# A two-direction recurrence with a separate instruction order for each direction, and an output stage whose last four tiles use PSUM banks of their own

### What does this kernel compute?

```python
def hgrn2_forget(z, lb_logits, layer):
    ...
    f = lb + (1.0 - lb) * jax.nn.sigmoid(z)
    return jnp.log(f), 1.0 - f
...
    # hgrn2_chunk_scan, for each chunk of tokens and each head
    b = jnp.cumsum(gc, axis=2)
    o_inter = jnp.einsum('bhtd,bhde->bhte', qc * jnp.exp(b), S)
    a = jnp.einsum('bhtd,bhtsd,bhsd->bhts', qc, jnp.exp(diff), kc)
    o_intra = jnp.einsum('bhts,bhse->bhte', a, vc)
    S = jnp.exp(b_last) * S + jnp.einsum('bhsd,bhse->bhde', kc * jnp.exp(b_last - b), vc)
...
    o_h = (o_fwd + o_bwd).transpose(0, 2, 1, 3)
    o_h = o_h * lax.rsqrt(jnp.mean(jnp.square(o_h), axis=-1, keepdims=True) + RMS_EPS)
    o_h = o_h.reshape(B, T, D_HG) * hg_norm_gain.astype(jnp.float32)
    o_h = o_h.astype(x.dtype) * jax.nn.silu(g_h)

    y = jnp.einsum('bte,ed->btd', jnp.concatenate([o_a, o_h], axis=-1), w_out) + b_out
    r = (DEEPNORM_ALPHA * x + y).astype(jnp.float32)
    # then the layer norm of r over its 1,024 features, times ln_gain, plus ln_bias
```

### What was edited?

The loop over n is split by direction on TensorE, ScalarE and VectorE, with another order in each. ScalarE starts an iteration with the gate of unit n+2 and takes the decay of unit n+1 after it; the gate's first two results share one buffer, and the two decay exponentials change buffers, the key's first. The running totals of the scan get a column of their own for each chunk, so the copy of the carry is gone. The RMS norm's scale and the output gate are added as logarithms on VectorE (`addlog`) and go through one exponential. The residual of one tile is one VectorE instruction for both halves, and the negated mean times scale moves from VectorE to ScalarE (`moments`). The backward state products use another PSUM bank. Tiles 12 to 15 come after the loop: 12, 13 and 14 accumulate 7 of their 8 products in six banks before the last unit's output, and their gain runs on VectorE rather than GpSimd.

```diff
-    BKV, BY1 = PV[0][:, 0, :], PV[0][:, 1, :]
+    BY = PV[0]
     BT, BA = PV[1][:, 0, :], PV[1][:, 1, :]
     BV, BO = PR[0][:, :], PR[1][:, :]
+
+
+    def by(k, half):
+        return BY[:, half, :] if k < 13 else ((BZ, BT), (BV, BO), (BQ, BA))[k - 13][half]
+
+    def bkv(n):
+        return PV[0][:, 0, :] if n < 20 else BV
...
+            def yhalf(k, half, cs, first, last):
+                t = (3 - k // 4) * 512 + (k % 4) * 128
                 w = W[4] if half == 0 else W[1]
...
+                out = by(k, half)
+                if first:
+                    e.matmul(out, lhsT=ONES16[0:1, :], rhs=BO16[0:1, half * 512:half * 512 + 512], start=True, stop=False)
+                for c in cs:
+                    lhs = OA[:, c, t:t + 128] if c < 4 else OH[(k // 4) % 2][:, c - 4, (k % 4) * 128:(k % 4) * 128 + 128]
+                    ins = e.matmul(out, lhsT=lhs, rhs=w[:, c, :], start=False, stop=last and c == cs[-1])
+                return ins
...
+            for n in range(-2, 20):
+                z, o = n + 2, n - 1
+                zblk(z)
+                if n >= 0:
+                    tmat(n)
+                    vblk(4 + n)
+                else:
+                    vblk(2 * n + 4)
+                    vblk(2 * n + 5)
+                if o >= 0 and unit(o)[3]:
+                    omat(o)
+                if z < 20 and unit(z)[3]:
+                    qhblk(z)
+                if n >= 0:
+                    kvmat(n)
+
+            for n in range(20, 41):
                 z, o, k = n + 2, n - 1, n - 29
...
+                bo = 20 <= o < 40 and unit(o)[3]
                 if z < 40:
                     zblk(z)
...
+                if n < 40:
+                    tmat(n)
+                if o < 40 and unit(o)[3]:
+                    omat(o)
+                if bo:
+                    ghblk(o)
+                if n < 40:
                     kvmat(n)
...
+                if bo:
                     ssmat(o)
                 if 0 <= k < 16:
...
+                    ytile(k)
+
+            e.wait_ge(S["voh"], 15)
+            for k in range(12, 15):
+                if k == 12:
+                    e.wait_ge(S["vr"], 12)
+                elif k == 13:
+                    e.wait_ge(S["ae"], 40)
+                    e.wait_ge(S["aket"], 40)
+                else:
+                    e.wait_ge(S["vst"], 160)
+                    e.wait_ge(S["vo"], 16)
+                for half in range(2):
+                    yhalf(k, half, range(7), True, False)
+            e.wait_ge(S["voh"], 16)
+            for k in range(12, 15):
+                yhalf(k, 0, (7,), False, True)
+                yhalf(k, 1, (7,), False, True).then_inc(S["pY"], 1)
+            e.wait_ge(S["vgt2"], 16)
+            e.wait_ge(S["alns"], 16)
+            yhalf(15, 0, range(8), True, True)
+            yhalf(15, 1, range(8), True, True).then_inc(S["pY"], 1)
...
+            def fgate(z):
+                d, g, h, local = unit(z)
+                x = X[z % 2][:, 1:513]
+                e.wait_ge(S["pz"], z + 1)
+                if z >= 2:
+                    e.wait_ge(S["vke"], z - 1)
+                e.activation(out=x, in_=BZ, func=AF.Exp, scale=-1.0, bias=dc(D_NZ + 4 * d + h)).then_inc(S["ae"], 1)
+                e.wait_ge(S["ae"], z + 1)
+                e.activation(out=x, in_=x, func=AF.Ln, bias=dc(D_ONE)).then_inc(S["al1"], 1)
+                e.wait_ge(S["al1"], z + 1)
+                e.activation(out=SIG[z % 2][:, :], in_=x, func=AF.Exp, scale=-1.0).then_inc(S["asg"], 1)
+                e.wait_ge(S["asg"], z + 1)
+                e.activation(out=x, in_=SIG[z % 2][:, :], func=AF.Ln, scale=dc(D_OML + 4 * d + h), bias=dc(D_LB + 4 * d + h)).then_inc(S["alf"], 1)
...
+            def decay(u):
+                d, g, h, local = unit(u)
+                e.wait_ge(S["vsu"], u + 1)
+                e.activation(out=X[u % 2][:, 1:513], in_=Y1[u % 2][:, :], func=AF.Exp, scale=-1.0 if d == 0 else 1.0).then_inc(S["akx"], 1)
+                if local:
+                    e.wait_ge(S["akx"], u + 1)
+                    e.activation(out=Y1[u % 2][:, :], in_=Y1[u % 2][:, :], func=AF.Exp, scale=1.0 if d == 0 else -1.0).then_inc(S["aqx"], 1)
...
+            def meansq(o):
+                x = loc(o) - 16
+                e.wait_ge(S["pSS"], x)
+                e.activation(out=RS[:, :], in_=BA, func=AF.Ln, scale=1.0 / 128.0, bias=dc(D_RE)).then_inc(S["alns"], 1)
+
+            def oscale(o):
+                x = loc(o) - 16
+                e.wait_ge(S["vad"], x)
+                e.activation(out=GE[o % 2][:, :], in_=GE[o % 2][:, :], func=AF.Exp, scale=-1.0).then_inc(S["ags"], 1)
+
+            def moments(k):
+                v = MV[k % 2]
+                e.wait_ge(S["vag"], k + 1)
+                e.activation(out=v[:, 14:15], in_=v[:, 13:14], func=AF.Ln, bias=dc(D_LE)).then_inc(S["alnv"], 1)
+                e.activation(out=v[:, 16:17], in_=v[:, 12:13], func=AF.Identity, scale=-1.0).then_inc(S["amn"], 1)
+                e.wait_ge(S["alnv"], k + 1)
+                e.activation(out=v[:, 14:15], in_=v[:, 14:15], func=AF.Exp, scale=-0.5).then_inc(S["arsv"], 1)
+                e.wait_ge(S["arsv"], k + 1)
+                e.wait_ge(S["amn"], k + 1)
+                e.activation(out=v[:, 15:16], in_=v[:, 16:17], func=AF.Identity, scale=v[:, 14:15]).then_inc(S["anm"], 1)
...
+            for n in range(-2, 20):
+                z, u, o = n + 2, n + 1, n - 1
+                fgate(z)
+                if n >= 0:
+                    ket(n)
+                if u >= 0:
+                    decay(u)
+                if o >= 0 and unit(o)[3]:
+                    ofevac(o)
+                if z < 20 and unit(z)[3]:
+                    qevach(z)
+
+            for n in range(20, 46):
                 z, u, o, k = n + 2, n + 1, n - 1, n - 30
...
+                bo = 20 <= o < 40 and unit(o)[3]
+                if z < 40:
+                    fgate(z)
+                if n < 40:
+                    ket(n)
+                if o == 19:
+                    ofevac(o)
+                if bo:
+                    square(o)
+                if u < 40:
+                    decay(u)
+                if bo:
+                    ogate(o)
                 if 0 <= k < 16:
...
+                    moments(k)
+                if bo:
+                    meansq(o)
                 if 0 <= k < 16:
...
+                    rnorm(k)
+                if bo:
+                    oscale(o)
...
+            def addlog(o):
+                x = loc(o) - 16
+                e.wait_ge(S["alns"], x)
+                e.wait_ge(S["agl"], x)
+                e.scalar_tensor_tensor(out=GE[o % 2][:, :], in0=RS[:, :], scalar=0.5, in1=GE[o % 2][:, :],
+                                       op0=ALU.mult, op1=ALU.add).then_inc(S["vad"], 1)
+
+            def ogated(o):
+                _, g, h, _ = unit(o)
+                x = loc(o) - 16
+                e.wait_ge(S["ags"], x)
+                e.scalar_tensor_tensor(out=GE[o % 2][:, :], in0=BQ, scalar=cc(C_GH + h), in1=GE[o % 2][:, :],
+                                       op0=ALU.add, op1=ALU.mult).then_inc(S["vgt2"], 1)
+
+            def oprod(o):
+                _, g, h, _ = unit(o)
+                x = loc(o) - 16
+                e.wait_ge(S["vgt2"], x)
+                if 4 - g >= 2 and h == 0:
+                    e.wait_ge(S["pY"], 4 * (3 - g))
+                e.scalar_tensor_tensor(out=OH[(4 - g) % 2][:, h, :], in0=O32[o % 2][:, :], scalar=cc(C_GAIN + h), in1=GE[o % 2][:, :],
+                                       op0=ALU.mult, op1=ALU.mult).then_inc(S["voh"], 1)
...
+            for n in range(-2, 20):
+                z, u = n + 2, n + 1
+                if n >= 0:
+                    scored(n)
+                scan(z)
+                if n >= 0:
+                    vevac(4 + n)
+                if u >= 0:
+                    kprod(u)
+                    qprod(u)
+                if n >= 0:
+                    state(n)
+                else:
+                    vevac(2 * n + 4)
+                    vevac(2 * n + 5)
+                    if n == -1:
+                        final(15)
+
+            for n in range(20, 41):
+                z, u, o, k = n + 2, n + 1, n - 1, n - 30
                 bo = 20 <= o < 40 and unit(o)[3]
+                ln = 0 <= k < 16
+                if n < 40:
+                    scored(n)
+                if ln:
+                    resid(k)
                 if bo:
...
+                    osum(o)
+                if ln:
+                    stats(k)
+                if 20 <= o - 1 < 40 and unit(o - 1)[3]:
+                    oprod(o - 1)
+                if ln:
+                    aggregate(k)
                 if z < 40:
                     scan(z)
...
+                if u < 40:
+                    kprod(u)
+                    qprod(u)
                 if bo:
...
+                    addlog(o)
+                if n < 40:
+                    state(n)
+                if bo:
```

(127 more changed lines are left out.)

312 lines of the change are left out of this document (73 added, 239 removed).

### Where does the old version spend its time?

The page is one execution under the profiler, slowest core; times in us unless marked ns, Lnnn a source line. Parts: engine busy times, 40 slices in busy tenths (PEclk is TensorE's granted clock), DMA queues, the critical chain, the costliest instruction groups (busy, mean ns, idle before and its releaser), DMA issues.

```text
span 662.2 us, 11921 instructions; the slowest of 8 cores (656.2 to 662.2 us)
## 1 busy us (share of the span) xinstructions
PE 516.9 (78%) x3488; PEld 242.8 (37%) x3488; DVE 475.9 (72%) x840; ACT 422.7 (64%) x679; POOL 194.3 (29%) x142
## 2 busy tenths in 40 slices
PE   0889699889987667888888875676887879787791
PEld 0334244445444323444444432233333333343230
DVE  1223068998989866777777776687789888888572
ACT  2345387787876345776777765688877677765331
POOL 6000003221222310033222230021105644456577
PEclk9989899999998798999999998688899798798796
DMA  9999939520315840000000009001101122112233
GB/s 134 155 184 183 199 89 184 112 104 9 113 58 120 124 68 1 1 1 1 1 2 1 2 1 187 6 1 64 65 2 63 65 96 97 65 64 97 96 132 123
DMA packets 29663, 50.81 MB, mean 77 GB/s; under 512 B 1440, under 2 KB 23584, under 8 KB 29472
## 3 DMA queue, kind: packets, MB, share of 16 engines
q0 software_dynamic: 19808, 17.83, 19.8%
q1 hardware_dynamic: 9792, 32.22, 14.3%
HBM read 56.86 MB, written 8.39 MB: 99 GB/s over the span
## 4 chain that ended last, share of the span: by engine, by line
ACT 27%; PE 23%; DVE 22%; issue 16%; DMA 5%; POOL 3%; ACTq 1%; DVEq 1%; another core or an unknown queue 1%; POOLq 0%
PE pr L215 11%; DMA xt<-xT 5%; ACT y L622 4%; DVE y L774 4%; PE ps L215 4%; ACT sig L624 3%; ACT x L620 3%; ACT x L626 3%; DVE rb L721 2%; DVE p L713 2%; PE pr L448 2%; ACT x L582 2%; PE pv L289 2%; DVE y L789 2%; ACT px L546 2%
## 5 line engine op out<-in xcount | busy, mean ns | idle before, releaser
L215 PE MATMUL ps<-xt,w 128*128 128x512 bf16 x576 | 149.4, 406 | 0.2 <-ACT x L620 0.2
L215 PE MATMUL pr<-xt,w 128*128 128x512 bf16 x384 | 94.3, 393 | 4.8 <-DMA w<-w_in 4.8
L934 POOL TENSOR_TENSOR rb<-tg,rb 128x512 f32<-128x512 f32 x16 | 30.3, 1895 | 186.5 <-DVE rb L721 186.5
L215 PEld LDWEIGHTS ps<-xt,w 128*128 128x128 bf16 x576 | 54.7, 103 | 62.9 <-issue 15.2
L980 POOL TENSOR_TENSOR s<-yr,cm 128x384 bf16<-128x384 f32 x32 | 26.5, 828 | 166.8 <-DVE yr L819 166.8
L215 PE MATMUL pr<-w,xs 128*128 128x512 bf16 x160 | 39.4, 411 | 21.8 <-DMA w<-w_in 17.2
L995 POOL TENSOR_TENSOR lnb<-lnb,lnp 128x1024 f32<-128x1024 f32 x16 | 41.2, 2577 | 50.7 <-ACT lnb L653 50.7
L721 DVE RECIPROCAL rb<-pv 128x256 f32<-128x256 f32 x32 | 55.8, 1745 | 0.0
L976 POOL TENSOR_SCALAR s<-yc,cm 128x128 bf16<-128x128 f32 x32 | 39.0, 1219 | 54.6 <-ACT cm L590 54.6
L215 PEld LDWEIGHTS pr<-xt,w 128*128 128x128 bf16 x384 | 35.1, 100 | 47.8 <-issue 12.9
L546 ACT ACTIVATE px<-ps 128x928 f32<-128x928 f32 (+1 forms) x48 | 46.5, 970 | 7.9 <-PE ps L265 7.9
(11 more groups left out here) (112 smaller groups left out, 1074.6 us busy)
## 6 DMA issues: line engine op xcount, KB each, us to landing
stg<-tab SPq DMA_DIRECT2D x12, 896.0 KB, 5.1
w<-w_in POOLq DMA_DIRECT2D x8, 1024.0 KB, 14.5
lnb<-xN SPq DMA_DIRECT2D x16, 512.0 KB, 3.4
out<-lnb SPq DMA_DIRECT2D x16, 512.0 KB, 2.6
xt<-xT POOLq DMA_DIRECT2D x4, 1024.0 KB, 30.0
xt<-xT POOLq DMA_DIRECT2D x4, 512.0 KB, 11.7
w<-w_out POOLq DMA_DIRECT2D x2, 1024.0 KB, 15.1
vx<-vx SPq DMA_DIRECT2D x16, 120.0 KB
```

The costliest lines, as they stand in the source:

```text
L215: ins = e.matmul(out, lhsT=lhs(k), rhs=rhs(k), start=(k == 0), stop=(k == 7))
L934: e.tensor_tensor(out=RB[u % 2][:, :], in0=TG[u % 3][:, :], in1=RB[u % 2][:, :], op=ALU.mult).then_inc(S["gpr"], 1)
```

### How fast was the old version?

| item | value |
|---|---|
| median of 3 runs | 661.65 us |
| the profiled execution | 663.77 us |
| its span on the slowest core | 662.2 us |
| PE busy | 516.9 us, 78% |
| DVE busy | 475.9 us, 72% |
| ACT busy | 422.7 us, 64% |
| POOL busy | 194.3 us, 29% |
| chain that ended last, by engine | ACT 27%, PE 23%, DVE 22%, issue 16% |

### Faster or slower?

Change in run time: -2.9%.

The changed kernel took 644.62 us (median of 4 runs, 643.79 to 645.40) against 662.21 us for the kernel before. The ratio is 0.9714, 95% interval 0.9650 to 0.9778: faster by 17.6 us, where 38 were forecast, and 0.6 us outside the stated range.

A forecast was written before the change was run, and what follows sets the result against it. It took queue order as the bound, no engine being saturated where the change acts. Savings of 14 + 2 + 9 + 7 + 8 = 40 us gave 621.65; 2 us off for new waits made 624 us, 8 in 10 between 608 and 644.

The forecast's parts named there:

- Forward, forecast -14: Forward local stretch: 136.00 us for about 16 units, 8.5 us each, falls to about 7.6, saving 14 us.
- Non-local units, forecast -2 together: Non-local units: they keep the gate-scan-product ring and save about 2 us together.
- the ring of gate, scan and key product: Gate reuses the buffer the key product reads, so the three follow one another; with TensorE sets about 7.6 us forward.
- Backward without output tiles, forecast -9: About 9 backward units at 10.3 us fall to about 9.3, near VectorE's load plus waits, saving 9 us.
- with them, forecast -7: Backward with output tiles: about 8 units at 13 us fall to about 12.1 through fewer waits and work, saving 7 us.
- Tail, forecast -8: Last unit's product to last bias addition's end, 33.7 us: four gains moved to VectorE break GpSimd's queue, 8 us shorter.
- The strongest counter-case: Backward units wait for logarithm sum, 1 us in each of 16; forward gain shrinks to 4; near 666 us; slower 0.04.

### Why was the prediction right in direction and wrong in size?

The forecast was 38 us faster, 624 us; the change brought 17.6, to 644.62. Stretches are told by the scans on VectorE, one for each of the 40 units of the recurrence (0 to 19 forwards, 20 to 39 backwards, output tiles from about 31), all on one core, core 5, whose span went from 659.4 to 637.4 us; the slowest core gained 18.4. A ring is a chain of waits through several queues that comes back to where it began; the longest one sets the period of a unit.

**Main cause of the outcome.** Two stretches give 26.8 us on core 5: the forward direction 12.84 us (period 7.67 to 7.05 us), and the backward units with output tiles 13.93 us (period 13.5 to 11.66 us). Forwards, the chain of waits of the kernel before ran once per unit from ScalarE's evacuation of the outputs over its next gate, the scan on VectorE and ScalarE's decay to the next evacuation, 7.67 us; with the next gate ahead of the decay this ring is gone, and the chain runs through TensorE's projections. This is read from the traces. No run undoes the forward order alone: with ScalarE's old order put back into the changed kernel it took 803.54 us, because another ring of 12.1 to 13.1 us closed. So the share of VectorE's lighter work (115.66 us busy before, 106.92 after) is not separated. The gain with output tiles is a joint effect, and runs show it: with the new orders but two exponentials per unit, both ahead of the tile's normalisation, the kernel took 667.74 us, with the one exponential but the old orders 660.54 us, against 662.21 before and 644.62 with both. New orders, new buffers and the joined residual came together in these runs.

Two other stretches of queue order hold gain back, each measured by undoing it: tiles 12 to 14 opened together and closed together cost 7.5 us (637.13 without), and the state product ahead of the gate projection around the backward non-local units costs 7.4 us (637.23 without). Both mends in one kernel were not run.

**Forward, forecast -14.** Reason and sign were right, the size was 3.5 us too large: the 16 local units gained 10.46 us. The stretch of 136 us was divided by 16 units and holds about 18, so that the old period was 7.67 us and not 8.5; the new one is 7.05 and not 7.6. TensorE went from 82% to 90% busy.

**Non-local units, forecast -2 together.** The four forward ones brought 2.38 us. For the backward ones this step failed: scan 20 to 27 went from 49.97 to 52.70 us. The forecast followed only the ring of gate, scan and key product. In the changed TensorE order the state product stands between two gate projections and waits for the key copy, which ScalarE now does after the gate. Projection, gate, copy and state product form a second, longer ring: 7.5 to 8.3 us each in units 23 to 26, against 6.5 to 7.3 in the kernel before. Moving the projection of four units alone brought 6.0 to 6.4.

**Backward without output tiles, forecast -9; with them, forecast -7.** The first of the two stretches, 420 to 513 us for 9 units at 10.3 us, was cut wrongly: the output tiles' matmuls begin at 479.18 us on that core, so the 10.3 us is a mean of units of at most 10.1 us without tiles and of some 13.5 us with them. The true local units without tiles gained little: scan 27 to 31 went from 39.65 to 37.12 us. The forecast took an engine's busy time plus a margin as the period; that holds only where no ring is longer. Scan 31 to 39, with tiles, gained 13.93 us, twice the forecast 7: the old period was 13.5 us and not 13, the new one 11.8 on average and not 12.1. At the same time the mean granted clock rose from 0.92 to 1.00 and VectorE's work fell from 96.04 us in 109 to 80.17 in 94. That the two forecasts together, 16 us, come so near the 15.4 us measured from scan 25 to the last unit's product is luck.

**Tail, forecast -8.** The step that failed worst: from the last unit's product to the end of the last bias addition the slowest core took 38.1 us instead of 33.7, 4.4 longer where 8 shorter was forecast. The forecast counted VectorE's work for five tiles from the moment at which the last product is ready, and took their matmuls as done. They were not even begun: tile 12 waits for a bank that VectorE frees only after that product. TensorE worked from 605.59 to about 619.5 us before it signalled the first tile, and VectorE idled 12.23 us. With the tiles finished one by one the last bias addition started 29.7 us after the product on core 5, against 31.4 in the kernel before. So even the mended tail gives 1.7 us and not 8: four gains moved to VectorE bring its time per tile to 4.3 us, hardly below GpSimd's 4.8.

**The strongest counter-case** named a coupling of ScalarE and VectorE through the logarithm sum, at 1 us in each of 16 units; its 666 us comes out only if the tail's 8 us are counted as well. From 500 to 550 us on core 5 of the changed kernel, four units, VectorE waited 1.0 us in all for the logarithm. The sum is what makes the new order pay: without it the period from scan 31 to 39 was 13.07 us instead of 11.79.

### What carries over to other kernels?

In this kernel, with its in-order queues, the period was the longest closed ring through all of them, not the busiest engine plus a margin: follow each queue from an instruction to what it waits for and to what stands ahead of that, until the walk returns. Change the orders of all queues together; one put back alone cost 159 us here, 803.54 instead of 644.62. Work done ahead in spare banks failed here because its first wait ended late and no finished piece was signalled at once; look for what frees the first bank. And before a stretch is divided by its units, count them by an instruction that occurs once in each.

### What did the runs show of the hardware that was not expected?

**VectorE stretched by GpSimd.** The key product, which reads two SBUF tiles, takes 0.69 us, but this one in the kernel before (timeline, slowest core) started during a GpSimd instruction:

```profile
541.25 2.35 POOL L997 TENSOR_TENSOR lnb<-lnb,lnp 128x1024 f32<-128x1024 f32 x1
...
542.61 1.54 DVE L850 SCALAR_TENSOR_TENSOR ke<-sig,y 128x512 bf16<-128x512 f32 x1
```

It ended 0.55 us after GpSimd's. The last gain of the changed kernel shows the same, 2.12 us instead of 1.20, and a 128x1 product took up to 2.19 us (0.16 at best), from 635.81 to 638.00 us beside a GpSimd addition of 635.64 to 637.98:

```profile
634.95 2.35 POOL L1167 TENSOR_TENSOR lnb<-lnb,lnp 128x1024 f32<-128x1024 f32 x1 [1.73 <-DVE lnb L996]
636.25 2.12 DVE L996 TENSOR_TENSOR lnb<-lnb,lnp 128x1024 f32<-128x1024 f32 x1 [1.45 <-ACT lnb L710]
```

The Trainium skill, page "SBUF — State Buffer", section "Who interferes with whom", says that a VectorE instruction with two SBUF inputs contends with a GpSimd instruction that reads SBUF. These traces agree, for instructions of 128x1024 and 128x512 as for one of 128x1. In the changed kernel none of the 40 key products is stretched, the longest takes 0.69 us: their mean is 684 ns instead of 839, 6.3 us less in all.

**The lower clock costs what lies on the ring.** The same 8 matmuls of a projection took 1.89 us in some units and 3.62 us in others of one run. The lower level came around the backward non-local units, where TensorE idled 3.9 us in each, and made up, by these two durations, about 1.7 of the 8.1 to 8.3 us of the ring that held the projection. It came there in the kernel before too (3.52 us, at 405.77 us on core 5), with units of 6.5 us. And with the projection moved off the ring the units took 6.0 to 6.4 us, although the mean granted clock was still 0.82.
